# Feature-major chunks first in the first input projection, and a sample-attention schedule two loads shorter, in a one-core hybrid decoder step

### What does this kernel compute?

```python
def rmsnorm(x, g):
    xf = x.astype(jnp.float32)
    xf = xf * lax.rsqrt(jnp.mean(xf * xf, axis=-1, keepdims=True) + EPS)
    return xf.astype(x.dtype) * g
...
# one combined projection of the normed tokens: 7784 columns, split into
# q, k, v (3 x 512), indexer queries (1024), indexer keys (64) and weights (16),
# and the inputs of the two scan mixers
...
def dsa_sample(q, k_new, v_new, qi, ki_new, wi, cache_k, cache_v, cache_kidx, layer, page_table, rel_bias, topk):
    ...
    sc = jnp.where(adm, indexer_scores(qi, wi, ki_all), -jnp.inf)
    _, idx = lax.top_k(sc, topk)
    ...
    kg = jnp.where(is_new, gather_rows(k_new, new_idx), cache_k[layer, phys, row].astype(k_new.dtype))
    vg = jnp.where(is_new, gather_rows(v_new, new_idx), cache_v[layer, phys, row].astype(v_new.dtype))
    return sparse_attend(q, kg, vg, qpos[None, :, None] - idx, valid, rel_bias)
```

### What does the change do?

Five things:

1. In `chunk_plan` the N chunk of indexer keys moves from first to third place, so pi's load 0 is an F load and its loads 8 to 11 are the N loads.
2. The wait for a tile of `h` (`tile_ready`) moves from the N branch to load 0 of the F branch.
3. In pi, only load 1 is split among the tiles (after tile 8), and loads 2 and 3 like all later ones; the masks of load 0 stand ahead of `turn_out` on VectorE.
4. In pm, VectorE's steps are booked with smaller yields (10 to 8, 12 to 10, 17.5 to 16), and `DVE_LOWS` and the places of the attention on TensorE and ACT move two loads earlier (the first two of them one load).
5. `gathers_by`, which deals out the gathers and the rows of q, has another formula.

```diff
--- before.py
+++ after.py
@@ -55,9 +55,9 @@
 
 
     return [
-        ("N", [(C_KIW, 512)], N_KI),
         ("F", [(C_QI, 512)], 0),
         ("F", [(C_QI + 512, 512)], 512),
+        ("N", [(C_KIW, 512)], N_KI),
         ("N", [(0, 512)], 0),
         ("N", [(512, 512)], 512),
         ("N", [(1024, 512)], 1024),
@@ -363,6 +363,8 @@
                 if ld.kind == "F":
                     for k in range(KT):
                         wait_for_split(k)
+                        if front and n == 0:
+                            front.tile_ready(pe, k)
                         for a, x in ((0, 0), (0, 1), (1, 0)):
                             for y in range(2):
                                 first, last = k == 0 and a == x == 0, k == KT - 1 and a == 1
@@ -380,8 +382,6 @@
                         for k in range(4):
                             if m == 0:
                                 wait_for_split(k)
-                                if front:
-                                    front.tile_ready(pe, ld.k0 + k)
                             for a, x in ((0, 0), (1, 0), (0, 1)):
                                 first, last = ld.step == k == a == x == 0, ld.step == 3 and k == 3 and x == 1
                                 if first and b + m >= banks:
@@ -411,8 +411,8 @@
                 front.roots_out(act)
                 for k in range(KT):
                     front.tile_high(act, k)
-                    if k % 4 == 0 and k:
-                        high(k // 4)
+                    if k == KT // 2:
+                        high(1)
             else:
                 high(1)
             for n, ld in enumerate(loads):
@@ -433,7 +433,7 @@
                     act.dma_start(dst, stage[kept, b % 4, 0:cols]).then_inc(stored[b % 4], 16)
                 if side:
                     side.scalar(act, 2 * n)
-                if (4 if front else 2) <= n + 2 < N:
+                if n + 2 < N:
                     high(n + 2)
                 if side:
                     side.scalar(act, 2 * n + 1)
@@ -451,16 +451,15 @@
                     dve.tensor_scalar(bits(mask[:, q, whole(q, n)]), bits(raw[:, q, whole(q, n)]), HIGH, None,
                                       ALU.bitwise_and).then_inc(masked[q], 1)
 
+            mask_parts(0)
             if front:
                 front.turn_out(dve)
-            mask_parts(0)
-            if front:
                 for k in range(KT):
                     front.tile_parts(dve, k)
-                    if k % 4 == 3 and k < KT - 1:
-                        mask_parts(k // 4 + 1)
+                    if k == KT // 2:
+                        mask_parts(1)
             spent, work = 0, side.vector(dve) if side else iter(())
-            for n in range(4 if front else 1, N):
+            for n in range(2 if front else 1, N):
                 mask_parts(n)
                 if low_on_dve(n):
                     low(dve, n)
@@ -476,9 +475,9 @@
             if front:
                 for k in range(0, KT, 2):
                     front.tile_low(pool, k)
-                    if k % 4 == 0 and k:
-                        low(pool, k // 4)
-            for n in range(4 if front else 1, N):
+                    if k == KT // 2:
+                        low(pool, 1)
+            for n in range(2 if front else 1, N):
                 if not low_on_dve(n):
                     low(pool, n)
                 for _ in range(side.pool_steps(n) if side else 0):
@@ -1796,9 +1795,9 @@
 WINS = 8
 VALUES = 6
 SHARE = 105
-DVE_LOWS = 19
-
-AT_SPREAD, AT_PLACES, AT_LOGITS, AT_SOFTMAX, AT_WEIGHTS, AT_VALUES, AT_OUT = 8, 7, 37, 36, 39, 40, 54
+DVE_LOWS = 17
+
+AT_SPREAD, AT_PLACES, AT_LOGITS, AT_SOFTMAX, AT_WEIGHTS, AT_VALUES, AT_OUT = 6, 5, 33, 32, 35, 36, 50
 
 
 def rows_of(segment):
@@ -2150,11 +2149,11 @@
 
     def gathers_by(self, n):
 
-        if n < 4:
+        if n < 3:
             return 0
         if n >= DVE_LOWS:
             return 2 * self.N
-        return RING + max(0, (SHARE * n - 770) * 2 // 35)
+        return 4 if n == 3 else RING + max(0, (SHARE * (n - 1) - 640) // 16)
 
     def pool_steps(self, n):
         return (n == 1) + self.gathers_by(n) - self.gathers_by(n - 1)
@@ -2218,7 +2217,7 @@
         for g in range(1, PAGES):
             step(dve.tensor_scalar(hit[:, :], capped[:, :], float(PAGE * g), jump[:, g:g + 1], ALU.is_ge, ALU.mult))
             step(dve.tensor_tensor(phys[:, :], phys[:, :], hit[:, :], ALU.add))
-            yield 10
+            yield 8
         dve.tensor_copy(hit[:, :], phys[:, :]).then_inc(s["phys_ready"], 1)
         step(dve.tensor_copy(pos[:, TOPS:], sb["c_toks"][first, T_NEWPOS:T_NEWPOS + DT]))
         step(dve.tensor_scalar(dead[:, 0:TOPS], pos[:, 0:TOPS], float(PAST), NEG, ALU.is_ge, ALU.mult))
@@ -2238,7 +2237,7 @@
             step(dve.tensor_scalar(near[:, :], dist[:, :], float(BUCKET_FROM[b]), drop[:, b:b + 1], ALU.is_lt,
                                    ALU.mult))
             step(dve.tensor_tensor(bias[:, :], bias[:, :], near[:, :], ALU.add))
-            yield 12
+            yield 10
 
         for n, (j, x) in enumerate(self.units):
             dve.wait_ge(self.rows_in[n % RING], 16 * (n // RING + 1))
@@ -2250,7 +2249,7 @@
             dve.wait_ge(s["multiplied"], n + 1)
             dve.tensor_reduce(self.lt[:, x, HA * j:HA * (j + 1)], prod[:, n % 2, :].rearrange("p (h e) -> p h e", h=HA),
                               AX.X, ALU.add).then_inc(s["reduced"], 1)
-            yield 17.5
+            yield 16
 
         dve.wait_ge(s["own_logits"], 1)
         own = self.own[:, :]
```

### What does the profiler show before the change?

How to read it: one execution, slowest core, us unless ns; L and a number is a source line. 1 busy time by engine, 2 the same in 40 slices (tenths; PEclk the granted TensorE clock), 3 DMA queues, 4 the chain that set the end, 5 groups by cost and what they waited for, 6 DMA issues and landing times. The chain is left out here.

```text
span 3963.4 us, 54349 instructions
## 1 busy us (share of the span) xinstructions
PE 3332.7 (84%) x22413; PEld 3025.0 (76%) x22413; DVE 2212.8 (56%) x3256; ACT 529.8 (13%) x1011; POOL 1398.7 (35%) x830
## 2 busy tenths in 40 slices
PE   7989997999835667753555998999999999999998
PEld 6937887987624456632224988999999999999998
DVE  6038976982183344435666456555555554546464
ACT  3131111221151021111221010000000000000000
POOL 4263333673221022120003334444443444444442
PEclk9999998999956578755566999999999999999999
DMA  5233324685321100124004222222222323232222
GB/s 175 83 88 98 94 86 114 196 254 156 110 76 33 43 1 1 32 75 153 0 0 147 83 64 80 91 86 86 86 89 82 93 80 95 81 90 86 86 86 99
DMA packets 412525, 353.01 MB, mean 89 GB/s; under 512 B 24106, under 2 KB 369290, under 8 KB 410901
## 3 DMA queue, kind: packets, MB, share of 16 engines
q1 hardware_dynamic: 383376, 285.58, 24.6%
q0 software_dynamic: 13440, 42.02, 3.4%
q10 hardware_dynamic: 15472, 21.90, 1.6%
HBM read 308.06 MB, written 42.61 MB: 88 GB/s over the span
## 5 line engine op out<-in xcount | busy, mean ns | idle before, releaser
L2454 POOL TENSOR_TENSOR om_ring<-om_raw,om_mask 128x1024 fp32r<-128x1024 f32 x288 | 741.6, 2575 | 1028.7 <-DVE om_ring L2557 1028.7
L2494 PE MATMUL om_ps<-om_h,om_ring 128*128 128x272 f32 x7680 | 983.9, 290 | 62.4 <-POOL om_h L2460 35.3
L2494 PEld LDWEIGHTS om_ps<-om_h,om_ring 128*128 128x128 f32 x7680 | 974.6, 190 | 69.6 <-issue 59.6
L2494 PE MATMUL om_ps<-om_hid,om_ring 128*128 128x272 f32 x6144 | 770.8, 288 | 0.0
L2494 PEld LDWEIGHTS om_ps<-om_hid,om_ring 128*128 128x128 f32 x6144 | 770.0, 188 | 0.0
L2557 DVE CAST om_ring<-om_mask 128x1024 fp32r<-128x1024 f32 x288 | 489.5, 1700 | 10.0
L320 POOL TENSOR_TENSOR w_ring<-w_raw,w_mask 128x1024 fp32r<-128x1024 f32 (+2 forms) x110 | 259.3, 2376 | 370.6 <-DVE w_mask L451 212.6
L371 PE MATMUL pm_ps<-h,w_ring 128*128 128x280 f32 x2688 | 364.3, 297 | 26.4 <-issue 11.7
L371 PEld LDWEIGHTS pm_ps<-h,w_ring 128*128 128x128 f32 x2688 | 355.7, 192 | 35.4 <-issue 28.3
L2565 DVE TENSOR_TENSOR om_x<-om_x,om_ps 128x272 f32<-128x272 f32 x288 | 113.0, 434 | 460.8 <-PE om_ps L2494 460.8
L389 PE MATMUL pq_ps<-w_ring,h 128*128 128x512 f32 (+2 forms) x1440 | 291.8, 365 | 7.7 <-POOL w_ring L320 7.6
(11 more groups left out here) (423 smaller groups left out, 3530.0 us busy)
## 6 DMA issues: line engine op xcount, KB each, us to landing
om_raw<-in_w_up SPq DMA_DIRECT2D x128, 512.0 KB, 4.2
om_raw<-in_w_down SPq DMA_DIRECT2D x128, 512.0 KB, 3.5
w_raw<-in_w_in SPq DMA_DIRECT2D x112, 512.0 KB, 4.1
om_raw<-in_w_out SPq DMA_DIRECT2D x32, 512.0 KB, 4.1
as_qb<-q_rows SPq DMA_DIRECT2D x32, 256.0 KB, 5.0
projT<-pm_stage ACTq DMA_DIRECT2D x56, 140.0 KB, 2.3
conv_x<-projT SPq DMA_DIRECT2D x28, 280.0 KB, 2.8
xT_scratch<-ln_xT SPq DMA_DIRECT2D x1, 4480.0 KB, 15.5
```

The source lines that it names most:

```text
L2454: pool.tensor_tensor(f32r(ring[:, s, 1, half_of(q)]), raw[:, q, :], mask[:, q, :], ALU.subtract).then_inc(split[q], 1)
L2494: ins = pe.matmul(ps[bank][:, 0:HM], w, f32r(src[:, b, k, kept_half(half)]), start=first, stop=last)
```

### How fast was the old version?

| | |
|---|---|
| median of 3 runs | 3968.89 us (3965.20 to 3972.75) |
| the profiled execution | 3965.2 us, span 3963.4 us |
| mean granted TensorE clock | 0.884 of full speed |
| TensorE busy / VectorE / GpSimd / ACT | 84% / 56% / 35% / 13% of the span |
| pi: last matmul ends | 191.5 us |
| pm: first matmul | 619.5 us |
| pm: last matmul ends | 1077.1 us |

### Faster or slower?

Slower: a run takes 2.6% more time than it did.

The changed kernel takes 4071.48 us (median of 4 runs, 4066.64 to 4075.31), the kernel before beside it 3967.2 us (4 runs, 3965.2 to 3972.75): a ratio of 1.026 with a 95% interval of 1.0242 to 1.0277, about 104 us slower. The forecast was 4063 us, in a range of 4045 to 4082. The profiled execution took 4072.5 us, its span is 4070.4, 107.0 more than before's 3963.4.

The account below looks back on a forecast made before the run. TensorE was taken to bound pi, VectorE to set the pace in pm's key phase. Pi +34 and pm +60 gave +94: 4059 us by the profiled execution, 4063 as a median, range 4045 to 4082.

Parts of the forecast that it names:

- VectorE's budget: Pm: VectorE's side work under smaller yields; without late keys, key loads of 14.1 us and pm losing 12 us.
- no late keys: Rival: in pm landings hide after all, so pm loses only 12 us; +46 in total, 4015 us; chance 0.14.
- +34 forecast: Pi: chunk order and load 0's mask ahead of turn_out move its end from 191.5 to 225.2 us; bounds +28, +41.
- the bound of +5: Pi: most that PSUM copies beside GpSimd's two load 0 subtractions could cost, 5 us; the sum took 0.
- a quarter busy from 41 to 80 us: Pi: sign that TensorE is only a quarter busy while tiles are made, with 141 us without gaps after.
- mask 8, forecast at 738.2: Pm: 14 us idle at the page table, then loads of 11.8 to 14.7 us, bring mask 8 to 738.2.
- Forecast 19.9 us a load: Pm: late keys stretch loads 8 to 16 to 18.4 to 21 us each, together 176.0 us.
- from there 1.31 us a unit: Pm key loads: after the first unit at +11.9 us, units follow 1.31 us apart, as the gathers are issued.
- upper bound of +72: Pm: loss if landings take their most (6.8 us), against the forecast +60.
- the choice between gathers and q: Pm: first gather issued +6.5 us behind the mask, rows of q +6.8; landings 5.7 and 5.0; first unit at +11.9.
- The clock in pm: Pm: a cold start of each key load (2.4 us) is hidden; 1 us of clock is added behind the keys.
- clock stays down: Rival: 7 us gaps keep pm's clock at half, key loads of 25.2 us instead of 19.7; +50, 4113; chance 0.05.

Follow-up runs that it names:

- The experiment with the keys ahead: Changed kernel with keys and rows of q asked for one load earlier in gathers_by; 4013.89 us, ratio 1.0124 to the kernel before.
- the run of the attention's part alone: Kernel before with only the sample-attention schedule and gathers_by changed, first projection call as before; 4045.35 us, ratio 1.0223.
- The subtractions on VectorE: Changed kernel with all of pm's low-half subtractions from load 1 on VectorE instead of GpSimd; 4024.15 us, ratio 1.0164 to the kernel before.
- the last experiment: Kernel before with the change's yields and places in pm, keys and q one load earlier, pm's subtractions on VectorE; 3950.12 us, ratio 0.9971.
- the one with the mask first: Kernel before with load 0's masks moved ahead of copying the transposed tokens out of PSUM; 3964.7 us, ratio 1.0019.

### Why was the prediction right, and where its sizes were off?

**Direction and mechanisms held.** Pi loses by the order of the chunks and by the mask; pm loses because keys come late, not because of VectorE's budget. The experiment with the keys ahead was the rival "no late keys" made real: forecast +12 for pm, measured +14.

**Pi: +34 forecast, +31 measured** (+32 by the end of the last matmul). Copies start at 25.23 (forecast 24 to 25), first tile 39.74 (40.7), last tile made at 79.0 (80.0), then 144.2 us to the last matmul (223.2 - 79.0; forecast 145.2). The tiles' pace was as summed: pairs of 4.22 us and one disturbed stretch (57.81 to 66.3). The end, forecast at 225.2, came at 223.2: one us less for the copies (11.1 us for 20, forecast 12.2), one less behind the last tile. No contention of the copies with GpSimd showed, the bound of +5 was not used. One sign missed: TensorE was to be a quarter busy from 41 to 80 us, and from 40 to 80 it is busy 22.3 us, more than half, at a mean granted clock of 0.59; the forecast's own 256 ns a matmul would have said so. It costs nothing, as the tiles set the pace there.

**Pm, before the keys: right.** TensorE idle 13.67 us at the row table (forecast 14). Pm starts 42.9 us later than before, so mask 8, forecast at 738.2, should come at 781.1, and came at 781.85.

**Pm, key loads: the mis-sized term.** Forecast 19.9 us a load (one of 21 with seven late units, six of 19.7 with six), measured 21.8. The first late unit of load 9 came 11.8 us behind the mask (forecast 11.9), but in the other loads 12 to 13.2 us. A part of that is a slip in the sum: its own terms for a key, issued at +6.5 and landed 5.7 later, give 12.2, and 11.9 is nearer to the figure for q. The step behind it was off too, "from there 1.31 us a unit, as the gathers are issued 1.31 apart": the second late unit came 2.75 us after the first (813.89 to 816.64), in the other loads 1.6 to 3.5; from there on it is mostly 1.32. Between mask 8 and the logits that makes 15.9 us more (973.75 against 957.9, the forecast 915 moved by 42.9). The landing times came from the earlier trace rows, taken where weights, q and keys are spread over the load; in the changed kernel they are asked for within 3 us (805.59 to 808.34) and the DMA engines are full (share 0.94 to 1.09). The changed kernel's trace has no landing times; in the run of the attention's part alone, which has its schedule, keys take 6.5 us in the median (4.5 to 7.8) and rows of q 6.9 (5.2 to 10.1) from 740 to 915 us, against 5.7 and 5.0 in the forecast. With the rows of q out of the burst, loads are 19.7 us apart. This term also took pm to its upper bound of +72 in the run of the attention's part alone, and in the changed kernel's profile, which has 8 us more behind the logits, past it.

**Pm, the choice between gathers and q: half right.** The forecast had both late at once and took the gathers as the ones that bind (84.0 us of waits against 8.0 for q). The subtractions on VectorE show that q alone would have cost most of it too.

**The clock in pm: right in its place, and hidden.** Each of the eight late key loads starts at 0.50, behind its idle time, and is at 1.00 some 3 to 6 us later (windows above for load 9); it takes 14.2 to 15.3 us instead of 12.59. That lies inside the wait for VectorE. The rival "clock stays down" fell: the phase's mean is 0.80, not 0.50. The Trainium skill ("TensorE: Matmul & The Clock Gate", section "HAM oscillation — how this bites in real kernels") warns of gaps that drop the clock over and over; the trace agrees, eight times here, but the loss shows in the end time only where TensorE is waited for, as at the row table of the last experiment.

**What no step had.** The scores stage, +11: two of its rows are below, and the eleven other profiles, whose code of this stage is the same, have 113.6 to 116.8 us there, so the change isn't its cause. The prompt attention, -14: its code and its count of matmuls are the same, and its length follows the granted clock of the stretch. It is 245.7 us at a mean of 0.65 in the changed kernel and 245.2 at 0.65 in the one with the mask first, 260.2 at 0.58 in the kernel before, and 256 to 265 at 0.56 to 0.60 in the others. As the clock of 0.65 came up with two quite different edits, it isn't put down to the change; what sets it wasn't found. In the sum 31 + 11 + 1 + 80 - 1 - 14 - 1 = 107 these two nearly cancel. The forecast had pi 3 us too long and pm 12 (by the 530.0) to 20 (by the 538.3) too short; that the errors have opposite signs, and the total came as close as +104 to +94, is partly luck.

### What carries over to other kernels?

When an engine's queue feeds another's work by a count per slot, compare for each slot what has been asked for with what will be consumed; a schedule with zero in store pays the whole chain of issue and landing in every slot, and 58 of 72 us came back here with one slot of lead. Take landing times from a stretch in which the transfers are as bunched as they will be. And before a side job is made shorter, ask whether anything waits for its end: the shortened key phase, with all its keys in time, gained nothing, while taking GpSimd's two-input subtraction away from beside VectorE gained 24 us in its stage and 15 to 16 in the kernel.

### What did the runs show of the hardware?

Two GpSimd subtractions (128 x 1024, two SBUF inputs) of 5 to 5.5 us hold VectorE's operations between SBUF tiles beside them, masks too: `23.34 1.97` above is one mask, which takes 0.69 undisturbed. VectorE does the same two subtractions in 2.34 us. Copies out of PSUM were not held: seven in 4.35 us above, while GpSimd subtracted from 25.39 to 27.76.

In one profile of the twelve, that of the changed kernel, engines pause for 5 to 8 us with nothing in the kernel that releases them. In the scores stage VectorE and ACT did so at once, as their timelines show:

```profile
254.20 0.69 DVE L1915 COPY ss_kiT<-ss_t 128x512 f32<-128x512 f32 x1 [6.77 <-remote]
...
256.32 0.60 ACT L1942 ACTIVATE ss_relu<-ss_s 128x512 f32<-128x512 f32 x1 [7.60 <-remote]
```

It happened once more behind the logits in pm (4.9 us). Their cause stays open.
